# Mixer outputs stored by group, keys and values loaded before the last chunk is done, and the first gate computed inside the attention

## The chip, the cores and the metric

The kernel runs on the 8 cores of one Trainium2 chip. Each core has its own TensorE (PE), VectorE (DVE), ScalarE (ACT), GpSimd (POOL) and SyncE (SP, which here only issues DMAs). The metric is the device time of one launch, in microseconds of the slowest core. No data pass between cores: two cores share one sequence of the batch, both compute the keys of the whole sequence, and each computes the outputs of its own half.

## The reference

One transformer layer over x [4, 4096, 1024] and a memory [4, 256, 1024], cut to what matters:

```python
x = x + 0.5 * swiglu(rms_norm(x), w_gate, w_up, w_down)        # d_ff 2752
proj = rms_norm(x) @ w_in
c_q_in, c_kv_in, k_r, u = split(proj)                          # 384, 256, 64, 512
y_mla = causal attention, 4 heads, q and k from c_q_in, c_kv_in, k_r   # key width 128 + 64 rope, value 128
y_ssm = s5_mixer(u)            # complex diagonal scan over the sequence, 32 groups of 16 channels, 64 states
#   y = C x + D u ; g = gelu(y) ; out = g * sigmoid(g @ w_glu + b_glu)
x = x + concat(rms_norm(y_mla), rms_norm(y_ssm)) @ w_o
x = x + memory_cross_attention(rms_norm(x), mem)
x = x + 0.5 * swiglu(rms_norm(x), w_gate2, w_up2, w_down2)
```

## The kernel before, in words

The program of each core has three stages, written by functions `a_*`, `c_*` and `d_*`, one for each engine. Every engine runs its list in order; they meet in semaphore waits (`w.wait_ge(*w.at(...))`).

**Stage A** goes through the sequence in 8 chunks of 512 positions. A chunk is one pass of the first SwiGLU: 22 gate and up tiles (`gu`), then 8 down tiles (`down`). The projections that follow from it are side work of the next chunk's pass, at places that `post_sides` gives: normed rows (`hb2`), `kr`, `ckv`, `cq`, then `u` (the mixer's input, stored to `uD` by `st_u`), then keys, values and queries (`kn`, `v`, `q`, with `st_kn`, `st_v`, `st_q`). The last chunk (7) has no next pass, so `order_a` puts its side work bare at the end. `ends_a` lists what has to be done before stage C: among it `st_q`, the landing of the last query store.

**Stage C** is the causal attention, 160 blocks of 128 keys by up to 512 queries for two heads (`attention_blocks`): score matmuls, an exponential on ACT into `PT`, value matmuls. The 4 query groups m have 16, 32, 48 and 64 of the blocks; group m reads key chunks 0 to 2m+1. The mixer runs between blocks, by the table `mixer_sides`: for each of 4 channel groups c, from block `CB[c]`, items `z` (PE, from tile `U`), `scan` and `turn` (DVE), `y` (PE, from tiles `TZ` and `CA`), and DVE brings each of 8 `y` results from PSUM bank 7 to the tile `yev`. All side items share bank 7: an item waits until the one before it is read out. The input comes by a long way: `uD` is loaded to `un`, POOL transposes it to `ud` and stores it to `udD` with 16 DMAs (`rearrange_u`), and SP loads `U` with 16 DMAs (`load_first`), then `TZ` with 16 and `CA` (`load_second`). `store_y(c)` writes all 8 results of c with 64 DMAs of 16 KB, in pieces of 128 bytes; the DVE step of `y` of c+1 waits for the whole of it (`y_st`).

**Stage D** begins when `ends_c` is met, among it `ym` 3, the landing of the last normed attention output. For each of 4 groups of 512 positions it loads `yg` (`load_y`, 4 DMAs of 256 KB; the profile shows `yg` as `xqf`, whose memory it is), does the gate (`gelu`, `glu`, the norm `gsum`, `yn` into `ycat`), `wo`, the cross attention, and the second SwiGLU pass. The gate and the rest of group m+1 are side work of pass m (`pre_d`); those of group 0 stand bare at the stage's head. `gth`, `gb`, `gsq`, `rx` are small tiles of the gate; profile names of the last three are `qx`, `xsq` and `rx`.

## Time and profile before

| | |
|---|---|
| time, median of 3 runs | 2636.54 us (2636.41 to 2640.53) |
| profiled execution, its own time | 2632.64 us |
| span of its slowest core | 2631.1 us |
| busy PE, DVE, ACT, POOL | 83%, 40%, 35%, 9% of the span |
| attention, first score to last value matmul | about 1385 to 1832 us |

The span is the time from a core's first to its last instruction. A wait is time in which an engine stood idle until what is named released it. The granted clock is the share of TensorE's full speed (2.4 GHz) that the chip allowed; 0.5 is 1.2 GHz. The profile's DMA share is the mean busy share of 16 DMA engines.

### The profile page before, as it was taken

How to read it: one execution, taken by the hardware profiler on the slowest of the kernel's cores; microseconds unless marked ns; L12 is line 12 of the kernel's file. 1: busy time of each engine (PE TensorE's matmuls, PEld its weight loads, DVE VectorE, ACT ScalarE, POOL GpSimd, SP SyncE). 2: the span in 40 equal slices, each digit the busy share in tenths (PEclk: the TensorE clock that was granted, in tenths of full speed). 3: DMA queues.
4: the chain of work that ended last, by engine and by line, in shares of the span. 5: the costliest groups of instructions: out<-in, count | busy, mean ns of one | idle time of the engine just before them, and what ended most of it. 6: DMA issues, size and time to landing. Idle time of an engine off the chain costs nothing.

```text
span 2631.1 us, 30293 instructions; the slowest of 8 cores (2611.9 to 2631.1 us)
## 1 busy us (share of the span) xinstructions
PE 2174.1 (83%) x10132; PEld 921.0 (35%) x10132; DVE 1055.4 (40%) x2136; ACT 919.2 (35%) x1506; POOL 229.5 (9%) x341
## 2 busy tenths in 40 slices
PE   5869998998989989999846856758165999989997
PEld 2424443443433434444312212212022434434443
DVE  2113356465574644342432634522243343343421
ACT  2403353443434433332434323325133233342310
POOL 1101100000000000000004534100000000000000
PEclk9979999999999999999968878879578999999999
DMA  9999987765876768676428233111803335362352
GB/s 199 167 158 188 204 226 181 214 165 151 204 157 168 178 147 192 157 164 131 116 69 260 65 73 88 44 31 17 208 9 112 100 123 166 109 199 93 101 167 87
DMA packets 158920, 367.69 MB, mean 140 GB/s; under 512 B 62896, under 2 KB 78896, under 8 KB 156464
## 3 DMA queue, kind: packets, MB, share of 16 engines
q1 hardware_dynamic: 131040, 256.69, 33.8%
q0 software_dynamic: 27728, 109.07, 22.8%
q8 instruction: 84, 1.38, 0.2%
q14 instruction: 68, 0.56, 0.1%
HBM read 368.46 MB, written 84.53 MB: 172 GB/s over the span
## 4 chain that ended last, share of the span: by engine, by line
PE 61%; DVE 14%; ACT 7%; DMA 6%; SPq 5%; issue 5%; POOL 1%; DVEq 0%; ACTq 0%; POOLq 0%
PE ps L384 13%; PE ps L365 12%; PE ps L371 11%; SPq L1342 3%; PE ps L1790 2%; PE ps L592 2%; PE ps L1466 2%; PE ps L1433 2%; DMA wgu<-i_ffn_wgu 2%; DVE hs L956 2%; DVE hbf L949 1%; DMA wd<-i_ffn_wd 1%; DMA xqf<-yD 1%; PE ps L1470 1%; PE ps L1804 1%
## 5 line engine op out<-in xcount | busy, mean ns | idle before, releaser
L365 PE MATMUL ps<-hbf,wgu 128*128 128x512 bf16 x1408 | 338.8, 384 | 22.2 <-DVE act L407 7.5
L384 PE MATMUL ps<-act,wd 128*128 128x512 bf16 (+1 forms) x1408 | 326.2, 384 | 25.4 <-DMA wd<-i_ffn_wd 25.3
L371 PE MATMUL ps<-hbf,wgu 128*128 128x512 bf16 x1344 | 320.6, 382 | 0.0
L407 DVE TENSOR_TENSOR act<-ps,sil 128x512 bf16<-128x512 f32 (+1 forms) x176 | 121.5, 690 | 307.4 <-PE ps L371 173.1
L1558 ACT ACTIVATE PT<-ps 128x1024 bf16<-128x1024 f32 (+3 forms) x160 | 142.9, 895 | 269.9 <-PE ps L1445 269.8
L384 PEld LDWEIGHTS ps<-act,wd 128*128 128x128 bf16 (+1 forms) x1408 | 137.3, 99 | 213.3 <-issue 66.9
L365 PEld LDWEIGHTS ps<-hbf,wgu 128*128 128x128 bf16 x1408 | 138.7, 99 | 187.6 <-issue 34.2
L371 PEld LDWEIGHTS ps<-hbf,wgu 128*128 128x128 bf16 x1344 | 132.6, 99 | 161.8 <-issue 5.7
L365 PE MATMUL ps<-hbf_d,wgu_d 128*128 128x512 bf16 x704 | 169.7, 385 | 15.1 <-DVE hbf_d L1957 15.1
L395 ACT ACTIVATE sil<-ps 128x512 f32<-128x512 f32 (+1 forms) x176 | 104.8, 595 | 194.3 <-PE ps L365 176.8
L384 PE MATMUL ps<-act_d,wd_d 128*128 128x512 bf16 x704 | 160.1, 380 | 0.0
L371 PE MATMUL ps<-hbf_d,wgu_d 128*128 128x512 bf16 x672 | 160.1, 381 | 0.0
L407 DVE TENSOR_TENSOR act_d<-ps,sil_d 128x512 bf16<-128x512 f32 x88 | 60.8, 696 | 203.4 <-PE ps L371 163.7
L698 ACT ACTIVATE hs<-xs 128x512 bf16<-128x512 f32 x64 | 40.4, 631 | 290.2 <-DVE xs L412 290.2
L412 DVE SCALAR_TENSOR_TENSOR xs<-ps,xs 128x512 f32<-128x512 f32 x64 | 44.1, 690 | 179.8 <-PE ps L384 179.5
L1433 PE MATMUL ps<-Qa,Ka 128*128 128x512 bf16 (+3 forms) x320 | 92.2, 372 | 27.5 <-DMA Va<-VD 27.5
L365 PEld LDWEIGHTS ps<-hbf_d,wgu_d 128*128 128x128 bf16 x704 | 69.4, 99 | 101.3 <-issue 21.3
L384 PEld LDWEIGHTS ps<-act_d,wd_d 128*128 128x128 bf16 x704 | 67.6, 98 | 93.4 <-issue 17.8
L1875 ACT ACTIVATE hs_d<-xs_d 128x512 bf16<-128x512 f32 x64 | 40.4, 631 | 160.3 <-DVE xs_d L1945 160.3
L1466 PE MATMUL ps<-PT,Va 128*128 128x512 bf16 (+3 forms) x320 | 91.0, 365 | 5.9 <-ACT PT L1558 4.7
L371 PEld LDWEIGHTS ps<-hbf_d,wgu_d 128*128 128x128 bf16 x672 | 66.2, 99 | 80.9 <-issue 2.9
L1790 PE MATMUL ps<-ycat,w_o 128*128 128x512 bf16 x256 | 66.5, 412 | 27.0 <-DVE ycat L1934 27.0
(313 smaller groups left out, 2702.0 us busy)
## 6 DMA issues: line engine op xcount, KB each, us to landing
wgu<-wguB SPq DMA_DIRECT2D x116, 512.0 KB, 5.6
wgu_d<-wguB SPq DMA_DIRECT2D x84, 512.0 KB, 3.6
wd<-wdB SPq DMA_DIRECT2D x44, 704.0 KB, 5.3
wgu<-i_ffn_wgu POOLq DMA_DIRECT2D x52, 512.0 KB, 14.3
wd_d<-wdB SPq DMA_DIRECT2D x32, 704.0 KB, 4.2
xs<-i_xT SPq DMA_DIRECT2D x8, 2048.0 KB, 13.3
wd<-i_ffn_wd POOLq DMA_DIRECT2D x20, 704.0 KB, 8.7
wguB<-wgu SPq DMA_DIRECT2D x21, 512.0 KB, 10.2
```

The costliest lines, as they stand in the source:

```text
L365: i = e.matmul(pg, lhsT=wt[:, k, 0:128], rhs=F["hbf"][:, k, :], start=k == 0, stop=k == 7)
L371: i = e.matmul(pu, lhsT=wt[:, k, 128:256], rhs=F["hbf"][:, k, :], start=k == 0, stop=k == 7)
L384: i = e.matmul(P[d % 4], lhsT=F["wd"][0:fs, s, f, :], rhs=F["act"][0:fs, f, :], start=f == 0, stop=f == NF - 1)
L395: e.activation(out=F["sil"][0:fs, f % 2, :], in_=P[2 * f % 4][0:fs, :], func=AF.Silu).then_inc(*ACs.up("sil", p, f))
L407: e.tensor_tensor(out=F["act"][0:fs, f, :], in0=up, in1=F["sil"][0:fs, f % 2, :], op=ALU.mult).then_inc(*DVs.up("act", p, f))
L592: i = e.matmul(b, lhsT=w_in[:, k, o:o + 128], rhs=hs[:, k, :], start=k == 0, stop=k == 7)
L956: e.scalar_tensor_tensor(out=hs[:, k, :], in0=F["xs"][c % 2][:, k, :], scalar=cst("g_mix", k), in1=F["rstd"][:, :], op0=ALU.mult, op1=ALU. ...
L1342: e.dma_start(out=yD[c, :, :, m, t, k, :].rearrange("g h j -> h g j"), in_=yev[16 * k:16 * k + 16, :, t, 32 * m:32 * m + 32]).then_inc(*dm ...
L1433: e.matmul(P[b + z][:, c0:512], lhsT=Ka[:, kb // 4, 2 * hp + z, ks], rhs=Qa[:, m % 2, 2 * hp + z, c0:512], start=True, stop=False)
L1466: e.matmul(P[4 + z][:, c0:512], lhsT=Va[:, kb, h * 128:(h + 1) * 128], rhs=PT[:, s, z, c0:512], start=i == 0, stop=i == ln - 1)
L1558: e.activation(out=PT[:, n % 4, :, c0:512], in_=PS[:, b:b + 2, c0:512], func=AF.Exp, scale=SCALE).then_inc(*ACs.up("exp", n))
L1790: i = e.matmul(b, lhsT=w_o[:, k, d * 128:(d + 1) * 128], rhs=ycat[:, k, :], start=k == 0, stop=k == 7)
```

## The change

Seven edits:

1. `store_y` takes one group g: one DMA of 128 KB in pieces of 1 KB, and `y` of c+1 waits only for the store of its own group. For that `yD` is laid out otherwise, and `load_y` reads it with 8 DMAs for a group of positions, in pieces of 128 bytes, where it was 4 with pieces of 2 KB.
2. `Ka`, `KRa`, `Va` become tiles for each key chunk. Queries 0 and key chunks 0 to 3 are loaded when the last down tile is done (`down` 7, 7), the rest behind the first load of `un`.
3. PE, ACT and DVE no longer wait for `ends_a` ahead of stage C, only for the last down tile and for the PSUM banks that they need.
4. The last chunk projects `u` ahead of `kr`, `ckv`, `cq`.
5. The gate of group 0 (`gelu`, 4 `glu`, `tanh`, squares, `gsum`, `yn`) moves into the attention, from block `GB` = 142 on, by the table `gate_sides`. The tanh step is done in one piece, from a copy of bank 7 in `gth`.
6. `w_glu`, `w_o` and `w_xq` are loaded by POOL once `y` 3, 7 is stored, no longer after `ends_c`.
7. The tiles of stages C and D are allocated in another order, so that these overlaps use free memory.

```diff
@@ order_a, the last chunk
-    for f in range(NF):
+    for f in range(3):
         out += was.get(f, []) + gu.get(f, [])
+    out += was[3]
+    for f in list(range(9, 14)) + list(range(3, 9)) + list(range(14, NF)):
+        out += gu.get(f, [])
@@ pre_d
-    gu = {0: [("gelu", m)], 1: [("glu", m, 0), ("glu", m, 1)], 2: [("glu", m, 2), ("glu", m, 3)], 4: [("gsum", m), ("yn", m)]}
+    gu = {}
+    if m:
+        gu = {0: [("gelu", m)], 1: [("glu", m, 0), ("glu", m, 1)], 2: [("glu", m, 2), ("glu", m, 3)], 4: [("gsum", m), ("yn", m)]}
@@
+    return {GB: [("gelu", 0)], GB + 2: [("glu", 0, 0)], GB + 4: [("glu", 0, 1)], GB + 6: [("glu", 0, 2)], GB + 8: [("glu", 0, 3)],
+            GB + 9: [("tanh", 0)], GB + 11: [("gsq", 0)], GB + 13: [("gsum", 0)], GB + 15: [("yn", 0)]}
@@ c_sp
+        w.wait_ge(*w.at("down", 7, 7))
+        w.wait_ge(*w.at("st_own", 6))
+        w.wait_ge(*w.at("hb2", 6, 7))
+        load_q(e, w, 0)
+        for c in range(4):
+            load_kv(e, w, c)
+        load_q(e, w, 1)
         for k in ends_a:
             w.wait_ge(*w.at(*k))
-        load_q(e, w, 0)
...
+        load_un(e, w, 0)
...
+            for kind, c, g in MS.get(n - 1, []):
+                if kind == "y":
+                    store_y(e, w, c, g)
...
                 if c and n == CB[c] + 1:
                     load_second(e, w, c)
-                    store_y(e, w, c - 1)
...
+            if n == CB[3] + 16:
+                for c in range(3):
+                    load_y(e, w, 0, c)
+            if n == GB - 4:
+                load_y(e, w, 0, 3)
@@ store_y
-        w.wait_ge(*w.at("y", c, 7, "free"))
-        for m in range(4):
-            for k in range(8):
-                for t in range(2):
-                    e.dma_start(out=yD[c, :, :, m, t, k, :].rearrange("g h j -> h g j"),
-                                in_=yev[16 * k:16 * k + 16, :, t, 32 * m:32 * m + 32]).then_inc(*dma["y_out"].up("y_st", c))
+        w.wait_ge(*w.at("y", c, g, "free"))
+        e.dma_start(out=yD[c, :, g, :, :, :, :].rearrange("k h t m j -> k h (t m j)"),
+                    in_=yev[:, g, :, :].rearrange("p t x -> p (t x)")).then_inc(*dma["y_out%d" % g].up("y_st", c, g))
@@ c_pe, and alike in c_act (no wait) and c_dve (down 7, 7)
-        for k in ends_a:
-            w.wait_ge(*w.at(*k))
+        w.wait_ge(*w.at("res", 7, 7))
+        last_banks = BANK_ORDER[-4:]
@@ mixer_dve, y
-                w.wait_ge(*w.at("y_st", c - 1))
+                w.wait_ge(*w.at("y_st", c - 1, g))
@@ d_sp
         for k in ends_c:
             w.wait_ge(*w.at(*k))
-        load_y(e, w, 0)
         load_m(e, w, 0)
@@ load_y
-        for c in range(4):
-            e.dma_start(out=yg[:, c, :], in_=yD[c, :, :, m, :, :, :].rearrange("g h t k j -> (g h) (t k j)")).then_inc(*dma["yg_in"].up("yg", m))
+        for t in range(2):
+            e.dma_start(out=yg[:, c, 256 * t:256 * t + 256].rearrange("p (k j) -> p k j", k=8),
+                        in_=yD[c, :, :, :, t, m, :].rearrange("k g h j -> (g h) k j")).then_inc(*dma["yg_in"].up("yg", m))
```

SP at the attention's head, before (`Ka`, `KRa`, `Va` are the keys, their rope part and the values of one chunk; `un` is the mixer's input):

```order
L1417 DMA QRa<-QrD 128x2x256
L1302 DMA Ka<-KnD 128x2048
L1303 DMA KRa<-krD 128x1024
L1304 DMA Va<-VD 128x2048
...
L1334 DMA un<-uD 128x4096
...
L1308 DMA rots<-rotD 128x1024
L1349 DMA L1T<-L1D 128x2x1024
L1355 DMA U<-udD 16x2048 x16
```

The same place in the change (`Kt`, `KRt`, `Vt` are the new tiles; the wait for `ends_a` stands ahead of `un`):

```order
L1348 DMA Vt<-VD 128x2048
L1476 DMA Qa<-QnD 128x4x256
L1477 DMA QRa<-QrD 128x2x256
...
L1397 DMA un<-uD 128x4096
L1361 DMA rots<-rotD 128x1024
L1346 DMA Kt<-KnD 128x2048
L1347 DMA KRt<-krD 128x1024
...
L1409 DMA L1T<-L1D 128x2x1024
L1415 DMA U<-udD 16x2048 x16
```

Two key chunks and queries stood ahead of `un` and six chunks between `un` and `U`; now four chunks stand ahead of the wait that `un` is behind, two between `un` and `U`, and the last two behind `TZ`, `CA` and the second `un`.

ACT in the last 20 blocks and after them, before (`PT` is the exponential of a block, `xqf` the gelu, `gth` the tanh, `xsq` the squares):

```order
L1558 ACTIVATE PT<-ps 128x2x384
L1558 ACTIVATE PT<-ps 128x1024 x3
L1558 ACTIVATE PT<-ps 128x2x256
...
L549 ACTIVATE lnd<-ps,eps_t 128x512
L551 ACTIVATE lnd<-lnd 128x512
L1851 ACTIVATE xqf<-xqf 128x512 x4
L1859 ACTIVATE gth<-ps,hglu 128x512
L1863 ACTIVATE xsq<-xqf 128x512
```

The same in the change:

```order
L1621 ACTIVATE PT<-ps 128x1024 x2
L1753 ACTIVATE xqf<-xqf 128x512 x4
L1621 ACTIVATE PT<-ps 128x1024
L1621 ACTIVATE PT<-ps 128x2x256
...
L1621 ACTIVATE PT<-ps 128x1024 x3
L1757 ACTIVATE gth<-gth,hglu 128x512 x4
L1621 ACTIVATE PT<-ps 128x2x256
L1621 ACTIVATE PT<-ps 128x1024
L1761 ACTIVATE xsq<-xqf 128x512 x4
L1621 ACTIVATE PT<-ps 128x1024 x2
L561 ACTIVATE rx<-ps,eps_t 128x512
L563 ACTIVATE rx<-rx 128x512
```

Fourteen steps of ACT moved from behind the attention to between its last blocks, in four places.

## Rows read from the trace of the kernel before

**Rows 1.** The list of waits, PE, 1400 to 1850 us: total, times, longest.

```profile
PE ps L1504 <- DVE yev L1664: 67.5, 8, 28.2
...
PE ps L1517 <- DMA CA<-CAD: 1.7, 2, 1.3
```

**Rows 2.** Timelines of PE and SP: start, duration, engine, instructions [idle before <-releaser].

```profile
1515.91 0.63 PE L1504 MATMUL ps<-U,L1T 128*64 128x256 bf16 x8 [1.33 <-DVE yev L1664]
...
1522.64 33.73 SPq L1342 DMA_DIRECT2D yD<-yev  x64
...
1558.88 1.87 PE L1453 MATMUL ps<-ysq,ones_bf 128*128 128x512 bf16 x4 [25.56 <-DVE yev L1664]
...
1655.36 1.07 PE L1504 MATMUL ps<-U,L1T 128*64 128x256 bf16 x8 [28.25 <-DVE yev L1664]
...
1748.04 1.07 PE L1504 MATMUL ps<-U,L1T 128*64 128x256 bf16 x8 [26.75 <-DVE yev L1664]
```

**Rows 3.** Timelines of DVE, SP and PE at the attention's head.

```profile
1364.09 0.42 DVE L1049 TENSOR_TENSOR Qr<-qa,rt 64x256 bf16<-64x256 f32 x1
...
1368.97 0.37 SPq L1416 DMA_DIRECT2D Qa<-QnD  x1
...
1385.33 1.01 PE L1433 MATMUL ps<-Qa,Ka 128*128 128x512 bf16 x2 [27.47 <-DMA Va<-VD]
```

**Rows 4.** Timelines of SP, POOL and PE, the way of the mixer's first input.

```profile
1378.86 1.86 SPq L1334 DMA_DIRECT2D un<-uD  x1
...
1390.91 7.59 POOL L1386 COPY ud<-un 128x4096 bf16<-128x4096 bf16 x1 [24.80 <-DMA un<-uD]
1399.11 8.37 POOL L1390 DMA_DIRECT2D udD<-ud  x16 [0.61 <-POOL ud L1386]
...
1414.12 12.09 SPq L1355 DMA_DIRECT2D U<-udD  x16
...
1436.94 1.07 PE L1504 MATMUL ps<-U,L1T 128*64 128x256 bf16 x8 [16.26 <-DMA U<-udD]
```

**Rows 5.** DMA issues, 1500 to 1560 us: count, KB each, median us to landing.

```profile
un<-uD SPq DMA_DIRECT2D x1, 1024.0 KB, 6.1
```

**Rows 6.** Timeline of all engines between attention and stage D.

```profile
1849.62 1.76 SPq L1744 DMA_DIRECT2D xqf<-yD  x4
...
1875.20 1.28 ACT L1851 ACT_TABLE_LOAD   x1 [32.28 <-DMA xqf<-yD]
...
1894.92 8.80 DVE L1934 SCALAR_TENSOR_TENSOR ycat<-xqf,hglu,rx 128x512 bf16<-128x512 f32 x4 [5.63 <-ACT rx L551]
...
1903.97 6.28 PE L1790 MATMUL ps<-ycat,w_o 128*128 128x512 bf16 x16 [11.95 <-DVE ycat L1934]
```

**Rows 7.** Timeline of ACT in a run of full blocks.

```profile
1798.35 1.02 ACT L1558 ACTIVATE PT<-ps 128x1024 bf16<-128x1024 f32 x1 [0.71 <-PE ps L1445]
```

**Rows 8.** Stretches: us, busy PE, PEld, DVE, ACT, POOL (instructions), clock, DMA share, GB/s.

```profile
1536.00:1550.00 14.00, 0.00 (x0) 0.00 (x0) 0.00 (x0) 0.00 (x0) 0.00 (x0) 0.55 0.21 35
...
1515.00:1523.00 8.00, 7.09 (x42) 2.31 (x42) 6.82 (x8) 2.86 (x3) 7.44 (x3) 1.00 0.56 115
...
1854.00:1876.00 22.00, 0.00 (x0) 0.00 (x0) 0.00 (x0) 0.80 (x1) 0.00 (x0) 0.50 1.02 188
```

**Rows 9.** Timeline of SP, the mixer's second tables.

```profile
1514.66 7.42 SPq L1367 DMA_DIRECT2D TZ<-stripD  x16
```

**Rows 10.** Timelines of SP and ACT in stage D.

```profile
1993.35 2.35 SPq L1744 DMA_DIRECT2D xqf<-yD  x4
...
2003.27 1.28 ACT L1851 ACT_TABLE_LOAD   x1 [13.97 <-DMA xqf<-yD]
2004.57 2.19 ACT L1851 ACTIVATE xqf<-xqf 128x512 f32<-128x512 f32 x4
...
2158.84 1.97 SPq L1744 DMA_DIRECT2D xqf<-yD  x4
...
2173.78 2.19 ACT L1851 ACTIVATE xqf<-xqf 128x512 f32<-128x512 f32 x4
```

More of the change, by code:

```diff
@@ L42 @@
 CB = [20, 49, 78, 107]
+GB = 142
 class Events:
@@ L1478, in c_pe @@
                 mixer_pe(e, w, it)
+            for it in GS.get(n, []):
+                gate_pe(e, w, it)
         norm(3)
@@ L1575, in c_dve @@
     def c_dve(e, w):
-        for k in ends_a:
-            w.wait_ge(*w.at(*k))
+        w.wait_ge(*w.at("down", 7, 7))
         e.tensor_copy(out=tri[:, :], in_=cst("tri", 0, 128)).then_inc(*DVs.up())
@@ L1665, in mixer_dve @@
                                    op0=ALU.mult, op1=ALU.add).then_inc(*DVs.up(*it, "free"))
-    ends_c = [("ym", 3), ("ymn", 3), ("ynorm", 3, "r"), ("yss", 3), ("y_st", 3), ("turn", 3, 3), ("turns", 3, 3), ("y", 3, 7, "free")]
-    FA = dict(F)
-    Ds = contextlib.ExitStack()
-    ffn_tiles(Ds, "_d")
-    FD = dict(F)
-    w_o = sb(Ds, "w_o", [128, 8, 1024], BF16)
-    w_xq = sb(Ds, "w_xq", [128, 8, 512], BF16)
-    w_xo = sb(Ds, "w_xo", [128, 4, 1024], BF16)
-    ycat = sb(Ds, "ycat", [128, 8, 512], BF16)
@@ L1678, in emit, with gate_pe @@
-    w_glu = sb(Ds, "w_glu", [128, 4, 512], BF16)
-    hbx = F["hs"]
-    xqf = sb(Ds, "xqf", [128, 4, 512], F32)
-    yg = xqf
-    qx = sb(Ds, "qx", [128, 4, 512], BF16)
-    gb = qx
-    xsq = sb(Ds, "xsq", [128, 4, 512], BF16)
-    gsq = xsq
-    gth = sb(Ds, "gth", [128, 2, 512], F32)
-    xPT = sb(Ds, "xPT", [128, 4, 2, 512], BF16)
-    ox = sb(Ds, "ox", [128, 4, 512], BF16)
-    rx = sb(Ds, "rx", [128, 2, 512], F32)
-    Ds.close()
-    F.update(FA)
+    def gate_pe(e, w, it):
+        if it[0] == "glu":
+            d = it[2]
+            w.wait_ge(*w.at("gb", 0))
+            w.wait_ge(*w.at("w_glu"))
+            bank7_pe(w, it)
+            for k in range(4):
+                i = e.matmul(P[7], lhsT=w_glu[:, k, d * 128:(d + 1) * 128], rhs=gb[:, k, :], start=k == 0, stop=k == 3)
+            i.then_inc(*PEs.up(*it, "p"))
+        elif it[0] == "gsum":
+            w.wait_ge(*w.at("gsq", 0, 3))
+            bank7_pe(w, it)
+            for k in range(4):
+                i = e.matmul(P[7], lhsT=ones_bf[:, :], rhs=gsq[:, k, :], start=k == 0, stop=k == 3)
+            i.then_inc(*PEs.up(*it, "ss"))
@@ new lines, in gate_act @@
+    def gate_act(e, w, it):
+        if it[0] == "gelu":
+            w.wait_ge(*w.at("yg", 0))
+            for c in range(4):
+                e.activation(out=yg[:, c, :], in_=yg[:, c, :], func=AF.Gelu_apprx_tanh).then_inc(*ACs.up("gelu", 0, c))
+        elif it[0] == "tanh":
+            for d in range(4):
+                w.wait_ge(*w.at("glu", 0, d, "free"))
+                e.activation(out=gth[:, d, :], in_=gth[:, d, :], func=AF.Tanh, bias=hglu[:, d:d + 1], scale=0.5).then_inc(*ACs.up("gth", 0, d))
+        elif it[0] == "gsq":
+            for d in range(4):
+                w.wait_ge(*w.at("gm", 0, d))
+                e.activation(out=gsq[:, d, :], in_=yg[:, d, :], func=AF.Square, scale=0.5).then_inc(*ACs.up("gsq", 0, d))
+        elif it[0] == "gsum":
+            w.wait_ge(*w.at(*it, "ss"))
+            rsqrt_act(e, w, it, P[7], rx_write(w, it), 512)
@@ new lines, in gate_dve @@
+    def gate_dve(e, w, it):
+        if it[0] == "gelu":
+            for c in range(4):
+                w.wait_ge(*w.at("gelu", 0, c))
+                e.tensor_copy(out=gb[:, c, :], in_=yg[:, c, :]).then_inc(*DVs.up("gb", 0))
+        elif it[0] == "glu":
+            w.wait_ge(*w.at(*it, "p"))
+            e.tensor_copy(out=gth[:, it[2], :], in_=P[7]).then_inc(*DVs.up(*it, "free"))
+        elif it[0] == "tanh":
+            for d in range(4):
+                w.wait_ge(*w.at("gth", 0, d))
+                w.wait_ge(*w.at("gb", 0))
+                e.scalar_tensor_tensor(out=yg[:, d, :], in0=gth[:, d, :], scalar=1.0, in1=yg[:, d, :], op0=ALU.add, op1=ALU.mult
+                                       ).then_inc(*DVs.up("gm", 0, d))
+        elif it[0] == "yn":
+            yn_dve(e, w, 0)
@@ new lines, in yn_dve @@
+    def yn_dve(e, w, m):
+        kk = ("gsum", m)
+        w.wait_ge(*w.at(*kk, "r"))
+        if m:
+            w.wait_ge(*w.at("wo", m - 1, 7, "p"))
+        for d in range(4):
+            o = ycat[:, 4 + d, :].rearrange("p (j k) -> p k j", k=L)
+            e.scalar_tensor_tensor(out=o, in0=yg[:, d, :].rearrange("p (k j) -> p k j", k=L), scalar=hglu[:, 4 + d:5 + d],
+                                   in1=rx[:, rx_slot(kk)[0], :].rearrange("p (k j) -> p k j", k=L), op0=ALU.mult, op1=ALU.mult
+                                   ).then_inc(*DVs.up("yn", m))
+        ev.now[kk + ("read",)] = ev.now[("yn", m)]
@@ L1692, in emit @@
+    ends_c = [("yn", 0), ("ym", 3), ("ymn", 3), ("ynorm", 3, "r"), ("yss", 3), ("turn", 3, 3), ("turns", 3, 3), ("y", 3, 7, "free")] + [("y_st", 3, g) for g in range(8)]
     RX = {}
```

118 lines of the change are left out of this document (79 added, 39 removed).

## Prediction

> **What bounds the kernel now.** I read the page first: PE is busy 83% of the span, so what can be won is PE's idle time, and the page's slices put most of it in the attention and right after it. So the second view is the list of PE's waits over that stretch, and the third the timelines around each long one. Five places carry nearly all of it.
>
> Three are alike [rows 2]: PE stands 25.56, 28.25 and 26.75 us, each time released by DVE's read of a `y` result, 80.6 us together. DVE had been waiting for the 64 stores of the channel group before, which SP issues at half a microsecond each, 33.73 us in all, while no engine works and the DMA engines are 0.21 busy [rows 8]. It is the issue of many small DMAs that costs, not their bytes. The list of waits [rows 1] has the same releaser eight times; the five short ones are the ordinary turn of bank 7 and stay.
>
> The fourth is the attention's head. DVE ends the last query work at 1364.5, SP may start its loads at 1368.97, when the last query store has landed, and PE's first score is at 1385.33 after 27.47 us of idling [rows 3]. Then PE runs 20 blocks and stands again 16.26 us, to 1420.7 + 16.3 = 1436.94, for the mixer's first `U` [rows 4]. The fifth is the seam to stage D: the last attention output is stored and SP goes on at 1849.62, `yg` is there only at 1875.20, then come gate and `yn`, and the first `wo` matmul is at 1903.97 [rows 6].
>
> **The change part by part**, each price against the profiled execution (span 2631.1, own time 2632.64). The median of the runs is 3.9 us above that execution, so I add 3.9 at the end.
>
> **Stores by group.** A group's buffer is written again a whole channel group later, tens of microseconds after its one DMA. The three stalls go: 80.6 us. Behind a stall the clock is still low: the granted clock was 0.55 in one (1.2 GHz is 0.5) and the eight `z` matmuls after it took 1.07 us in place of 0.63 [rows 2, 8]. I put 1.5 us for each restart, an estimate from these two (bounds 0.4, the `z` alone, and 4), so 4.5. What is late next is the second tables: PE already waits 1.7 us for `CA` in two of the groups, at most 1.3 [rows 1]; SP now puts the store of `y` 7, about 1.7 us with DVE's read, ahead of the 16 `TZ` issues (7.42 us [rows 9]), so I add 1.7 twice, 3.4. Net 81.7 (bounds 74 and 90).
>
> **Attention's head.** Keys and queries are loaded behind the last down tile, some 70 us before they are used; the early loads meet only stage A's own last stores. PE's first masked score then waits for DVE's masks, at about 1365 in place of 1386: the block stream comes 21 us earlier and reaches `z` at 1420.7 - 21 = 1399.7. But `un` still waits for 1368.97. From there: landing of `un` 7 us (6.1 when quiet [rows 5], 12 before, behind 3 MB of keys [rows 4]); the copy 7.6; 0.6 and 8.4 for POOL's issues; 4 for the landing (6.6 before, 1407.5 to 1414.1); 16 issues of `U` 8 us (7.42 for as many `TZ` issues [rows 9], 12.09 before); 4 for the last to land (10.7 before). That is 1408.6, so PE still waits 9 us here and the first `z` comes 28.3 us earlier. Bounds: 37 if the chain got ahead of the blocks, 10 if every piece took what it took before. DVE, held while POOL copies, sits inside PE's 9 us. The new order of the last chunk changes no count: PE's 32 `u` matmuls stand ahead of `kr`, `ckv`, `cq` instead of filling the time in which ACT evacuates these, and the rope step on DVE now comes behind the `u` reads; I charge 1 us (bounds -1 and 3). Its store, landed early, releases nothing, as the wait is for the queries. Net 27.3.
>
> **The seam.** SP's first act in stage D becomes the load of `ycat` and `xs_d`, at 1849.6. 512 KB should land in 4 to 5 us; `wo` starts at 1854.3 in place of 1903.97: 49.7 us. `w_o` is loaded by then: POOL issues `w_glu`, `w_o`, `w_xq` (7.3 MB as f32) at about 1800, at the 188 GB/s of [rows 8] 39 us, done at 1839. `xs_d` lands at about 1861, when PE has four banks full: 1 us.
>
> Against it stands the gate in the last 18 blocks. In a full block ACT is busy 1.02 us and idle 0.71 [rows 7], and PE runs only one block of scores ahead, so a burst on ACT delays PE by its length less about 0.7. Gelu: table load 1.28, four steps 2.19 [rows 10], and a table load back 1.28, less 0.7: 4.0. Tanh: 2.2 and between none and two table loads, less 0.7: 1.5 to 4.1, I take 2.8. Squares 2.2 less 0.7: 1.5. Logarithm and exponential 1.3 with none to two loads: 0.6 to 3.2, I take 1.9. PE's own 20 matmuls: four took 1.87 at the low clock [rows 2], so about 4.5 at the full one. Two idles of some 4 us let the clock fall: 3. Sum 17.7 (bounds 8 and 24). `yn` holds DVE 8.8 us [rows 6] from about block 156, and three blocks of 1.5 us are left, so the last read-out and what follows comes 2 us later. `y` 3, 7 is read at 1797, stored by 1801, its `yg` part there at about 1805, where ACT asks at 1806: 1 us (0 to 4). Net 49.7 - 1 - 17.7 - 2 - 1 = 28.0.
>
> On the table loads the Trainium skill has another price (ScalarE: Activation LUTs, What ACT_TABLE_LOAD costs): 1.28 us for the load and 1.38 of draining with each. This trace has the load at 1.28 and the gelu starting 1.30 after it [rows 10], so no drain; by the page four loads would cost 5.5 us more.
>
> **Loads of `yg` in small pieces.** In stage D each of three loads is now 8 DMAs and 8192 pieces of 128 bytes, in place of 512 of 2 KB. Nothing in the trace reads such pieces. Below: the stores of the same pieces, 35 GB/s at share 0.21, are 12.3 ns of one engine each, 6.3 us for a load over 16. Above: loads with pieces of 256 and 512 bytes, 115 GB/s at 0.56, are 30 ns each [rows 8], 15.3 us. Group 1's load is on PE's path: issued 1993.35, landed 2003.27, ACT waiting [rows 10]; it grows by 2 to 9, I take 4, nearer the stores since the pieces are as short. Those of groups 2 and 3 have 15 us between issue (2158.84) and use (2173.78); with 9 to 18 us they cost 0 to 3.5 each, I take 1. Sum 6 (bounds 2 and 16).
>
> The skill speaks against this edit (DMA: Bandwidth & Descriptors, Specifications): under 512 bytes a transfer leaves line rate, with a read-modify-write. The 128-byte stores at 12.3 ns show no such thing beside 30 ns for pieces three times as long; the first rival below is what it would mean.
>
> **Sum**: 81.7 + 27.3 + 28.0 - 6 = 131.0 us. 2632.6 - 131.0 = 2501.6, and 3.9 more for the median: 2505.5.
>
> **The rivals.**
>
> *Small reads are dear.* If a piece of 128 bytes read costs 60 ns, twice the 30 of the longer ones, a load takes 31 us: 23 more for group 1, 17 for groups 2 and 3, and 5 in the attention, where ACT would stand with the exponentials behind it: 62 in place of 6, 2562. [...] Against: 30 ns for 384 bytes in the mean is already in line with bytes. Chance 0.05.
>
> *The same, to the other side.* It turns the change slower when three loads lose 137 us together: (137 + 10 + 15 + 15) / 3 = 59 us a load, 115 ns a piece, nearly four times the dearest row. 2640 or more. Chance 0.02.
>
> *The mixer's way stays slow.* `un` now meets key chunks 4 and 5 and `rots` behind it in the same queue. If each landing stays what it was, the head gives 9 in place of 27: 2524. Chance 0.10.
>
> *The gate comes too early.* Where `yg` or `w_glu` (10 us before, with seven loads beside it) lands late, ACT stands inside the attention with the exponentials behind it and each microsecond is PE's. 10 us late, and bursts at their upper bound: 2522. Chance 0.10.
>
> *Another wait behind the stalls.* `TZ` and `CA`, or POOL's next `ud`, were hidden by them. If a third of 80.6 comes back: 2532. Chance 0.06.
>
> *All goes well*, gate at its lower bound, chain ahead of the blocks: 2486. Chance 0.09.
>
> **How the numbers follow.** The forecast has 0.57, the cases named 0.42, and 0.01 is left for no change at all, for which I see no mechanism; about 0.2% is what a measurement of this kernel can tell from no change. 2505.5 is the likeliest. Low end 2481, the good case and 5 more; high end 2535, which takes in the three cases at 2522 to 2532. Outside are 0.08 above and about 0.05 below. Faster 0.96, same 0.01, slower 0.03.
>
> **What would show it.** No wait of DVE for `yD` stores. PE's first score near 1365 and first `z` near 1408, with 9 us of idling for `U`. First `wo` about 28 us nearer to the attention's last regular block than now, with ACT's four bursts between exponentials. The load of group 1 landing 14 us after its issue. I am wrong if PE stands long for `xqf` in stage D, if `z` waits as long as before, or if the attention has a new wait of over 5 us beside gelu's.

## The result, and the profile after

The changed kernel runs in **2541.8 us** (median of 2532.5, 2538.8, 2544.8 and 2774.4), beside 2637.2 for the kernel before on the same chip: a ratio of 0.962, 95% interval 0.960 to 0.963. It gained 95 us where I had forecast 131; the time lies 36 us above the forecast and 7 above the range. In some runs a pair of cores or a whole die drew its projections (the first 1300 us) out at a lower granted clock, as in the one at 2774.4, so the ratios leave such runs out and experiments are also compared by the stretches behind the projections' last down tile, where such runs agree with the others.

The page of after, its slowest core, shows PE busier than the 83% of before:

```profile
span 2530.9 us, 30189 instructions; the slowest of 8 cores (2495.6 to 2530.9 us)
PE 2176.9 (86%) x10132; PEld 921.3 (36%) x10132; DVE 1054.4 (42%) x2140; ACT 918.1 (36%) x1507; POOL 230.1 (9%) x341
```

The list of PE's waits of after, 1290 to 1960 us, same core (total, times, longest):

```profile
PE ps L1529 <- ACT PT L1621: 32.0, 13, 24.8
PE ps L1890 <- DVE qx L2035: 18.2, 1, 18.2
PE ps L1905 <- DMA ycat<-ymD: 15.8, 1, 15.8
PE ps L1513 <- ACT ysq L1610: 10.5, 1, 10.5
PE ps L1905 <- DVE xs_d L2051: 8.9, 1, 8.9
...
PE ps L1499 <- DVE away L1644: 6.3, 1, 6.3
PE ps L1569 <- DVE yev L1730: 5.7, 7, 1.4
...
PE ps L1582 <- DMA CA<-CAD: 3.6, 2, 2.0
```

The last two lines (from 1400 to 1850) answer to [rows 1]: the waits for a `y` result, 67.5 us with a longest of 28.2, have become 5.7 with a longest of 1.4, and those for `CA` 3.6 in place of 1.7. But the first line is new: PE waits 24.8 us in one piece for an exponential.

I cut PE's timeline of every core at the same matmuls and took the median over the 8 cores for each stretch (us). These are the numbers that the rest of the text compares. "Weights behind yg", "gate behind" and so on are experiments below.

| stretch of PE | before | after | weights behind yg | gate behind | stores only | four mends, 128 B writes |
|---|---|---|---|---|---|---|
| to the end of the last down tile | 1291.8 | 1299.0 | 1295.8 | 1295.3 | 1293.0 | 1303.3 |
| to the end of the projections | 68.2 | 71.4 | 71.7 | 71.9 | 68.6 | 67.8 |
| to the first mask matmul | 24.9 | 7.3 | 7.3 | 7.3 | 24.6 | 7.3 |
| to the first `z` | 47.9 | 38.2 | 37.2 | 37.8 | 47.2 | 37.8 |
| to `z` of channel group 1 | 78.6 | 67.5 | 68.1 | 68.6 | 78.5 | 68.2 |
| to `z` of 2 | 95.0 | 68.4 | 68.8 | 68.4 | 68.0 | 72.2 |
| to `z` of 3 | 93.0 | 67.4 | 67.2 | 67.5 | 67.2 | 69.5 |
| to the last `y` | 88.5 | 62.8 | 63.9 | 63.0 | 62.5 | 65.2 |
| to the attention's last value matmul | 36.8 | 65.0 | 50.2 | 36.8 | 36.8 | 50.5 |
| to the last norm sum | 7.2 | 10.5 | 10.5 | 7.2 | 7.2 | 10.5 |
| to the first `wo` | 62.2 | 15.8 | 15.3 | 39.0 | 75.7 | 14.9 |
| to stage D's first `gu` | 78.6 | 86.2 | 87.5 | 78.5 | 78.2 | 79.2 |
| to the end | 647.0 | 652.1 | 652.5 | 652.0 | 650.5 | 647.0 |

**The 24.8 us.** Timelines of SP, POOL, ACT and PE of after around it:

```profile
1691.40 0.99 SPq L1856 DMA_DIRECT2D xqf<-yD  x2
...
1691.90 0.62 POOL L1862 DMA_DIRECT2D w_glu<-i_w_glu  x1 [75.42 <-DMA yD<-yev]
1692.51 0.56 POOL L1863 DMA_DIRECT2D w_o<-i_w_o  x1
1693.05 0.56 POOL L1864 DMA_DIRECT2D w_xq<-i_w_xq  x1
...
1718.51 1.28 ACT L1753 ACT_TABLE_LOAD   x1 [20.96 <-DMA xqf<-yD]
1719.80 2.19 ACT L1753 ACTIVATE xqf<-xqf 128x512 f32<-128x512 f32 x4
1722.01 1.28 ACT L1621 ACT_TABLE_LOAD   x1
...
1724.47 1.01 PE L1529 MATMUL ps<-PT,Vt 128*128 128x512 bf16 x2 [24.79 <-ACT PT L1621]
```

The last store of `y` lands; in the same microsecond SP asks for the last quarter of `yg` (0.26 MB in pieces of 128 bytes) and POOL, released by the same store, for 3.5 MB of weights. `yg` is there at 1718.5, 27 us later; ACT, which came to its gelu at 1697.6, has stood there for 21 us with the exponentials behind it. What the DMA engines did, first by queue in 1690 to 1720, then in the stretch 1700 to 1710 (columns as in [rows 8]):

```profile
q0 software_dynamic: 432, 3.67, 74.0%
q1 hardware_dynamic: 2199, 0.38, 7.9%
...
1700.00:1710.00 10.00, 0.00 (x0) 0.00 (x0) 0.00 (x0) 0.00 (x0) 0.00 (x0) 0.67 0.98 157
```

The queues once more, in 1700 to 1710 alone:

```profile
q0 software_dynamic: 95, 1.56, 96.9%
q1 hardware_dynamic: 95, 0.01, 1.5%
```

The 432 packets of the weights took 74% of the engines' time and `yg`'s small ones 8%. From 1700 to 1710 the DMA engines were 0.98 busy and every other engine stood still. In these 10 us 95 packets of weights moved, nearly all of 16 KB, and 95 pieces of `yg` of 128 bytes: one for one.

The last quarter of `yg` is two DMAs, and only the second was late. The first was issued 0.5 us ahead of the weights and landed after 4.4 us (2.6 to 4.4 on the eight cores); the second, 0.1 us ahead of them, after 26.6 (20.6 to 26.6). By the DMA records of core 5, 1416 of the 2048 pieces had been read when the first packet of weights moved, at 1694.9, and the other 632 took 23 us.

The reads of the three earlier quarters, some 30 us before and alone, show what the same pieces cost when nothing is beside them:

```profile
1661.00:1667.00 6.00, 5.99 (x32) 1.74 (x31) 3.51 (x8) 3.64 (x5) 0.00 (x0) 1.00 0.81 135
```

The DMA records of these 6 us hold 5257 pieces of 128 bytes at 13.0 ns of an engine each (the rest is mostly 128 pieces of 1 KB, a store of `y`). The stores' pieces in the kernel before took 11.3 ns each between 1536 and 1550. So a piece read costs close to my lower bound of 12.3. The pieces are cheap; their turn beside large packets is not.

**The head.** SP, PE, POOL and PE again, of after:

```profile
1300.03 0.37 SPq L1476 DMA_DIRECT2D Qa<-QnD  x1
...
1371.17 1.04 PE L1493 MATMUL ps<-Qa,Kt 128*128 128x512 bf16 x2
1378.50 0.37 PE L1499 MATMUL ps<-below,tri 128*128 128x128 bf16 x2 [6.29 <-DVE away L1644]
...
1388.68 7.60 POOL L1446 COPY ud<-un 128x4096 bf16<-128x4096 bf16 x1 [9.19 <-DMA un<-uD]
...
1416.43 0.91 PE L1569 MATMUL ps<-U,L1T 128*64 128x256 bf16 x8 [3.63 <-DMA U<-udD]
```

Keys are loaded 70 us early, PE goes from the last projection into the first score without a pause and stands 6.3 us for the masks, and waits 3.6 us for `U`, where [rows 3, 4] had 27.47 and 16.26.

**The seam.** DVE, PE, SP, PE, DVE and PE of after:

```profile
1754.65 8.90 DVE L1790 SCALAR_TENSOR_TENSOR ycat<-xqf,hglu,rx 128x512 bf16<-128x512 f32 x4 [8.48 <-ACT rx L563]
...
1768.99 1.86 PE L1513 MATMUL ps<-ysq,ones_bf 128*128 128x512 bf16 x4 [10.53 <-ACT ysq L1610]
...
1778.86 0.60 SPq L1842 DMA_DIRECT2D ycat<-ymD  x1
1779.51 0.61 SPq L1845 DMA_DIRECT2D xs_d<-x1D  x1
...
1786.69 9.72 PE L1905 MATMUL ps<-ycat,w_o 128*128 128x512 bf16 x32 [15.84 <-DMA ycat<-ymD]
...
1804.44 2.48 DVE L2051 TENSOR_TENSOR xs_d<-ps,xs_d 128x512 f32<-128x512 f32 x4 [29.11 <-DMA xs_d<-x1D]
...
1805.28 8.97 PE L1905 MATMUL ps<-ycat,w_o 128*128 128x512 bf16 x32 [8.86 <-DVE xs_d L2051]
```

`wo` starts 7.8 us after `ycat`'s load is issued (I had 5), and 46 us nearer to the last norm sum than before. PE then fills its free banks and stands 8.9 us, as `xs_d` lands only 25 us after its issue.

### The profile page after: what moved, and what is told of

It reads as the page before. It is cut to its first block, busy times and chain, and to the rows that moved or that the text cites. A ratio compares the mean times of both kernels' runs of the same rounds, so it can differ in the third digit from the quotient of the medians.

```text
span 2530.9 us, 30189 instructions; the slowest of 8 cores (2495.6 to 2530.9 us)
## 1 busy us (share of the span) xinstructions
PE 2176.9 (86%) x10132; PEld 921.3 (36%) x10132; DVE 1054.4 (42%) x2140; ACT 918.1 (36%) x1507; POOL 230.1 (9%) x341
## 3 DMA queue, kind: packets, MB, share of 16 engines
q8 instruction: 84, 1.38, 0.2%
## 4 chain that ended last, share of the span: by engine, by line
PE 60%; DVE 15%; DMA 10%; ACT 7%; issue 4%; SPq 2%; POOL 1%; DVEq 0%; ACTq 0%; POOLq 0%
PE ps L396 14%; PE ps L377 12%; PE ps L383 11%; DMA wgu<-i_ffn_wgu 3%; PE ps L1905 2%; PE ps L606 2%; DMA wd<-i_ffn_wd 2%; PE ps L1529 2%; DVE hs L970 2%; PE ps L1493 2%; DMA xqf<-yD 1%; DMA wguB<-wgu 1%; PE ps L1919 1%; DVE hbf L963 1%; PE ps L1952 1%
## 5 line engine op out<-in xcount | busy, mean ns | idle before, releaser
L377 PE MATMUL ps<-hbf_d,wgu_d 128*128 128x512 bf16 x704 | 171.6, 388 | 14.8 <-DVE hbf_d L2063 14.8
L1529 PE MATMUL ps<-PT,Vt 128*128 128x512 bf16 (+3 forms) x320 | 90.8, 365 | 35.2 <-ACT PT L1621 32.0
L1905 PE MATMUL ps<-ycat,w_o 128*128 128x512 bf16 x256 | 68.7, 422 | 39.7 <-DMA ycat<-ymD 15.8
L1493 PE MATMUL ps<-Qa,Kt 128*128 128x512 bf16 (+3 forms) x320 | 92.0, 371 | 0.0
## 6 DMA issues: line engine op xcount, KB each, us to landing
wgu<-i_ffn_wgu POOLq DMA_DIRECT2D x52, 512.0 KB, 15.1
xs<-i_xT SPq DMA_DIRECT2D x8, 2048.0 KB, 13.4
```

The source lines that it names most:

```text
L377: i = e.matmul(pg, lhsT=wt[:, k, 0:128], rhs=F["hbf"][:, k, :], start=k == 0, stop=k == 7)
L1493: e.matmul(P[b + z][:, c0:512], lhsT=Kt[kb // 4][:, 2 * hp + z, ks], rhs=Qa[:, m % 2, 2 * hp + z, c0:512], start=True, stop=False)
L1529: e.matmul(P[4 + z][:, c0:512], lhsT=Vt[kb // 4][:, kb % 4, h * 128:(h + 1) * 128], rhs=PT[:, s, z, c0:512], start=i == 0, stop=i == ln - 1)
L1905: i = e.matmul(b, lhsT=w_o[:, k, d * 128:(d + 1) * 128], rhs=ycat[:, k, :], start=k == 0, stop=k == 7)
```

## The experiments

**1. The weights behind yg.** One wait, on POOL:

```diff
         e.dma_start(out=w_glu...)
+        w.wait_ge(*w.at("yg", 0))
         e.dma_start(out=w_o...)
         e.dma_start(out=w_xq...)
```

> The changed kernel with one more wait: POOL issues w_o and w_xq only when the last part of yg of group 0 has landed; w_glu goes out before it as it did. Theory (the gelu in the attention stands 15 to 21 us because its 2048 pieces of 128 bytes share the DMA engines with 7 MB of weights issued in the same microsecond): ACT's wait for yg falls from 15 to 21 us on each core to under 8, the last part of the attention (from the last y result to the last value matmul, 65.0 us in the middle core) to about 50, and the time by 10 to 15 us against the changed kernel. Rival (reads of 128-byte pieces are slow by themselves): the wait stays at 15 us or more and the time where it is. What is left of w_o may then be late for the first wo: up to 5 us back.

Measured: 2514.2 us, ratio 0.954 (0.953 to 0.956), 27.6 below after. Its DMA list (KB each, median us to landing) and ACT's timeline on core 5:

```profile
xqf<-yD SPq DMA_DIRECT2D x2, 128.0 KB, 4.3
...
1683.46 1.28 ACT L1753 ACT_TABLE_LOAD   x1 [0.39 <-DMA xqf<-yD]
```

The landing takes 4.3 us in place of 15.5 (each is the mean of two DMAs; the later one takes 6.1 in place of 26.6), ACT's wait 0.4 in place of 21, and PE's longest wait for `PT` 4.2. The stretch to the last value matmul falls by 14.8 (65.0 to 50.2). On the median core all that lies behind the last down tile falls from 1222.9 to 1202.9, and on the slowest from 1231.0 to 1217.6; the remaining 7 or more of the 27.6 lies outside these stretches, in the projections and between runs, which the edit doesn't touch. That is more than the 10 to 15 us expected; the stretch itself fell as expected.

**2. The gate behind the attention**, where it was, with all the rest of the change:

```diff
-    GS = gate_sides()
+    GS = {}
```

> The changed kernel with the gate of group 0 back behind the attention, with its loads early as in the change. Forecast of the prediction for the part that this undoes: inside the attention the gate costs about 20 us, outside it about 28 (gelu to the end of yn, 1876 to 1904 in the kernel before), so this kernel should be 8 us slower than the change if yg came in time. Theory (yg comes late and its wait stands in the attention): the attention's last part falls from 65 to 37 us, the gap from the last norm's sum to wo grows from 16 to about 40, and the whole is the same as the change within 6 us, or up to 8 faster. Rival (the late yg costs little and the bursts of ACT are the cost): same sum, but the first gelu waits for yg here too.

Measured: 2514.9 us, ratio 0.955 (0.953 to 0.956). The attention's end is that of before (36.8 and 7.2), the way to `wo` 39.0, and from `wo` to `gu` 78.5. So of the 46 us that the first `wo` gained, 23 come from asking for `yg` and the weights early and not from the gate's place. Against the change as it was made the gate behind the attention is 16.0 us shorter by these stretches (161.5 beside 177.5) and 27 in whole runs, where I had expected at most 8: `yg` is as late here (its later DMA lands after 21 to 27 us), but nothing waits for it. And moving the gate in, with `yg` on time, gains 23.7 at the seam (39.0 to 15.3) and pays 13.4 + 3.3 in the attention and 9.0 behind `wo`: 2 us lost by the stretches, and no difference in the whole time (2514.2 beside 2514.9).

**3. The stores by group alone**, in the kernel before (edit 1 and nothing else).

> The kernel before with edit 1 alone: one store for each y group, the wait for it by group, and yg read in 128-byte pieces. Theory: each of the three mixer groups c = 1 to 3 loses 26 us between its first z and the next one's (95, 93, 88 become 68, 67, 63), 78 to 80 us in all, the head of the attention and the seam stay as before, and stage D pays 3 to 6 us for the small reads: 2558 to 2566. Rival (part of what the change won between the z items comes from the early keys or the shifted loads): less than 70 us, above 2570.

Measured: 2582.0 us, ratio 0.981 (0.978 to 0.984), above the 2558 to 2566 expected. The three stalls go, 27.0, 25.8 and 26.0 us. But the way to the first `wo` grows from 62.2 to 75.7. In this kernel `yg` is read at the seam beside four loads of weights, and now in small pieces. Its DMA list there, and PE's wait:

```profile
w_o<-i_w_o POOLq DMA_DIRECT2D x1, 2048.0 KB, 19.7
w_xq<-i_w_xq POOLq DMA_DIRECT2D x1, 1024.0 KB, 25.2
...
xqf<-yD SPq DMA_DIRECT2D x5, 128.0 KB, 29.8
...
PE ps L1775 <- DVE qx L1920: 53.3, 1, 53.3
```

In the kernel before PE waited 36.0 us at this place (same core). The same loss as in the changed kernel, at another place, with no gate in the attention.

**4. Small writes in place of small reads**, the changed kernel with the layout of `yD` of before: two stores for each result in pieces of 128 bytes, `yg` read in pieces of 2 KB.

```diff
-    yD = dscr("yD", [4, 8, 8, 16, 2, 4, 32], F32)
+    yD = dscr("yD", [4, 8, 16, 4, 2, 8, 32], F32)
```

> The changed kernel with yD laid out as before: each y group is stored by two DMAs in 128-byte pieces, yg is read in 2 KB pieces by four DMAs. Theory (pieces of 128 bytes are cheap alone, 12.3 ns of an engine, but each waits its turn behind large pieces of the weights): 128 large pieces in place of 2048 small ones get their turn sooner, so ACT's wait for yg of group 0 falls from 15 to 21 us to under 10, stage D loses its 3 to 10 us of waits for yg, and the time falls by 10 to 20 us. Rival (the order of issue decides, not the size of the pieces): ACT's wait stays at 15 us, and only stage D gains 3 to 5.

Measured: ratio 0.955 (0.953 to 0.957), best run 2514.3. The weights are where the change put them, and yet PE's longest wait for `PT` is 4 to 5 us. Its DMA list and ACT's timeline, core 5, show the last quarter of `yg`, issued half a microsecond ahead of the 3.5 MB, landing in 5.9 us:

```profile
xqf<-yD SPq DMA_DIRECT2D x1, 256.0 KB, 5.9
...
1705.54 1.28 ACT L1754 ACT_TABLE_LOAD   x1 [0.23 <-DMA xqf<-yD]
```

This does not separate the size of the pieces from the time of issue. The quarter is one DMA here, all of it 0.5 us ahead of the weights, and 80 of its 128 pieces had been read when the first packet of weights moved (core 5). Nor do pieces of 2 KB always hold their own: in the kernel before, 1 MB of `yg` in such pieces beside the weights was there only 25.6 us after its issue ([rows 6]). What fits all three is the count of pieces still to be read when the packets of weights begin, as the turns go about one for one: 48 here, 337 in the kernel before (until the last of them 305 packets of weights moved), 632 in the changed kernel (384). A run with small pieces, all of them issued ahead of the weights, was not made.

The end of the program (median core) is 647.0 again, as before. The stretches between the `z` grow by 2 to 9, and that from `wo` to `gu` is 91.4 in place of 86.2.

**5. Both mends** (1 and 4).

> The changed kernel with two edits at once: POOL's loads of w_o and w_xq wait until yg of group 0 has landed, and the stores of the mixer's output are made in pieces of 128 bytes so that the reads of it are in pieces of 2 KB again (the layout of before). Each of the two alone took about 27 us off. Theory: both did it by the same means, yg of group 0 landing on time, so together they take off no more than one: the wait of PE for PT in the last group stays under 5 us, and what is left is the small change of the second edit (the end of the program 5 us shorter, the stretches between the mixer's chunks 2 to 3 us longer each), so 2510 to 2520 us. Rival: the two are independent costs, and together they give 2490 or less.

Measured: 2509.5, 2510.3 and 2523.6 us, on another chip than 1 and 4, about what was expected if they are not additive; each removes the same wait (the stretch to the last value matmul is 50.3, as in 1).

**6. A dose**: `w_o` issued where the change has it, only `w_xq` behind `yg`.

> A dose between the changed kernel and the one with both weights behind yg of group 0: only POOL's load of w_xq (1 MB) waits for yg, and that of w_o (2 MB) is issued where the change puts it. Theory: the small pieces of yg wait their turn at the DMA engines beside the large packets of the weights for as long as there are such packets, so with 2.5 MB beside them and not 3.5 the last yg lands sooner by two sevenths of the delay: the stretch from the mixer's last y matmul to the last pv matmul is 59 us (57 to 62) against 65.0 with both and 50.2 with neither, and the median 2526 to 2535. Rival: yg's pieces only ever share with the first of the two loads, which is served in order, and w_xq comes behind them anyway: then the stretch stays at 63 or more and the time at 2540.

Measured: ratio 0.958 (0.946 to 0.970), best run 2531.9, and the stretch to the last value matmul 61.2 (59.6 to 64.0 on seven cores, 50.3 on one). `yg` lands in 9.1 us (the mean of 2.7 and 15.6), ACT waits 9.9:

```profile
xqf<-yD SPq DMA_DIRECT2D x2, 128.0 KB, 9.1
...
1684.67 1.28 ACT L1753 ACT_TABLE_LOAD   x1 [9.86 <-DMA xqf<-yD]
```

Experiment 1 still has the 0.5 MB of `w_glu` beside `yg`. So 3.0 MB more cost the 14.8 us and 2.0 MB more 11.0, where two thirds would be 9.9. The delay grows with the bytes that are asked for beside it, and the rival (only the first load counts, 63 or more) falls.

**7. The last chunk in the old order**, on top of 1.

```diff
-    for f in list(range(9, 14)) + list(range(3, 9)) + list(range(14, NF)):
-        out += gu.get(f, [])
+    (as before: was.get(f) and gu.get(f) for f in range(NF))
```

> The changed kernel with POOL's loads of w_o and w_xq behind yg of group 0 (2514 alone), and the last chunk's projections in the order of before (the mixer's inputs last), while the early loading of keys stays. Theory: the new order costs the tail of the last chunk 3 us and starts the chain un, ud, U that much earlier; undone, the stretch from the end of the last down projection to the end of the projections falls from 71.7 to 68.5, and the stretch from there to the first scan z grows by 8 to 16 us with a wait of PE for U of 12 to 20 us; 2522 us (2518 to 2528). Rival: z does not wait for U by then in any order, and the time falls by the 3 us to 2511.

Measured: best run 2523.2. By stretches the last chunk's tail 68.6 in place of 71.7, and the way to the first `z` 37.1 in place of 37.2. My theory fell and its rival held. `U` is no later in the old order, since the chain starts when `ends_a` lets SP go, and that waits for the last query store in either order. PE's waits in this kernel, core 2, up to the second `z`:

```profile
PE ps L1496 <- DVE away L1641: 6.3, 1, 6.3
...
PE ps L1566 <- DMA U<-udD: 1.3, 1, 1.3
```

The edit "last chunk's mixer inputs ahead" costs 3 us and buys nothing.

**8. Keys and programs behind the end of the projections**, as before, on top of 1: four waits for `ends_a`.

> The changed kernel with POOL's loads of w_o and w_xq behind yg of group 0 (2514 alone), and the attention's programs of SP, PE, ScalarE and VectorE waiting for the end of the projections as before, so that queries and keys are loaded only then; the new order of the last chunk stays. Theory: PE stands still at the head for 25 to 28 us again, and the stretch from the end of the projections to the first mask matmul grows from 7 to 32 or less; of this some comes back since the chain of U now runs under it, so the two stretches up to z together grow by 15 to 27; 2529 to 2541. Rival: the early loads also slow the projections themselves (stage A was 3 to 7 us longer in every kernel that has them), in which case the time before the end of the projections falls by 3 to 7 and the sum is 2525 to 2535.

Measured by stretches: 25.7 to the first mask, 46.1 more to `z`, so 27.3 longer, and 5 more to the second `z`. PE's wait, core 5:

```profile
PE ps L1497 <- DMA Vt<-VD: 26.6, 1, 26.6
```

That is the whole 27.3 by which after beats before there, with the new order of the last chunk in place. The early loads don't slow the projections that run beside them: from the last down tile to the end of the projections both kernels take 71.7. The time up to the last down tile says nothing here, as in either kernel these loads are issued only behind it.

**9. w_xo behind xs_d**, on top of 1 (`w.wait_ge(*w.at("xr", 0))` ahead of its load).

> The changed kernel with POOL's loads of w_o and w_xq behind yg of group 0 (which alone ran at 2514), and its load of w_xo behind the landing of xs_d of group 0 as well. Theory: at the seam the 1 MB of w_xo takes its share of the DMA engines from ymD's read into ycat and from x1D's read into xs_d, so both come sooner without it: PE's wait for ycat falls from 13 to about 10 us, the wait for xs_d (5.6 on core 5) goes, and the stretch from the first wo matmul to the first gu matmul falls from 87 back to 79; 2504 us. Rival: xs_d is late because its load is issued late, or because the eight loads of wgu_d crowd it; then the stretch stays at 85 or more and the time at 2512 to 2516. Another rival: w_xo is then late for the xo matmuls, which would show as a wait for w_xo before them.

Measured: best run 2515.5; the stretch from `wo` to `gu` 82.3 in place of 87.5, on single cores 78.8 to 88.9. The direction is right, the size 5.2 us where I expected 8.5, and the best run is no shorter than those of 1.

**10, 11, 12. The mends together.** Three mends are 1, 7 and 9; the fourth sets SP's loads of `wgu_d` (six of 0.5 MB ahead of the first pass, not the eight that the expectation counts) behind `xs_d` as well, and with them all that SP issues later:

```diff
         load_m(e, w, 0)
+        w.wait_ge(*w.at("xr", 0))
         for i in range(NS):
             load_wgu(e, w, 1, i)
```

> Three edits that each took time off alone, in one kernel: w_o and w_xq behind yg of group 0, w_xo behind xs_d of group 0, and the last chunk's projections in the order of before. By the stretches they are independent: 2514.2 less 3.1 (the last chunk's tail, 71.7 to 68.6) less 5 (from the first wo to the first gu, 87.5 to 82) gives 2506 (2503 to 2510). Rival: the chain of un, ud and U is late again in some cores and PE waits for U, which gives back 8 us: 2514.

> The kernel with three mends, and SP's eight loads of wgu_d (0.5 MB each) behind the landing of xs_d of group 0 too. Theory: xs_d (2 MB) is late because some 7 MB are asked for together with it; alone behind ycat it lands in 8 to 11 us and not in 14 to 20, PE's wait for it (0.8 to 7 us by core) goes, and the stretch from wo to gu is 79 on every core; 2503 us. Rival: the FFN's weights are then late for the first gu matmuls, or the load of xs_d is bound by its own queue and no faster; then 2506 or more.

> The kernel with three mends, but with group 0's gate computed behind the attention, where it was before the change (its reads of yg stay early). It asks what the gate's place is worth once yg, xs_d and the order are mended. Theory by the stretches: in the attention the gate costs 13.7 in the last group and 3.3 at the last norm and saves 23.7 at the seam, and with xs_d on time it loses at most 3 between wo and gu; so this kernel is 3 us (0 to 6) slower than the one with three mends: 2509. Rival, my prediction's numbers for the gate: it would be slower by 10 or more (2516).

Measured by stretches. With three mends: last chunk 68.6, no late `U` (36.8), `wo` to `gu` 84.4 (78.8 to 87.1). With four: 79.2, on every core between 77.5 and 79.7. The DMA lists of 1 (core 5) and of the four mends (core 1):

```profile
xs_d<-x1D SPq DMA_DIRECT2D x1, 2048.0 KB, 17.7
```

```profile
xs_d<-x1D SPq DMA_DIRECT2D x1, 2048.0 KB, 10.5
```

With the gate behind the attention, from the last `y` to the first `gu`: 36.8 + 7.2 + 39.0 + 78.5 = 161.5, beside 50.9 + 10.5 + 15.1 + 79.2 = 155.7 for the four mends. (The kernel with the gate behind has three mends; the fourth has little to give there, as its 78.5 is what the kernel before took.) The gate's place is worth 5.8 us once everything that it reads, and everything behind it, is on time; 1 with three mends (51.0 + 10.5 + 14.9 + 84.4 = 160.8), less than I expected. In the change as it was made it costs 16.0 (experiment 2).

**13, 14. The four mends timed**, alone and with the 128-byte writes of 4.

> The kernel with four mends as before, whose stretches behind the last down projection are on record, timed again in whole runs, since the projections of that run were drawn out on two of its four pairs of cores and its whole time says nothing. Theory: the sum by stretches holds: 2514.2 less 3.1 (old order) less 8.3 (from wo to gu, 87.5 to 79.2) = 2503 us (2498 to 2507), a ratio of 0.950 to before. Rival: the slowest core is another one in each run, for its own reasons, and takes back what the median core gains: 2510, no better than any single mend.

> The kernel with four mends (w_o and w_xq behind yg, w_xo and the wgu_d loads behind xs_d, the last chunk in the old order) and the mixer's stores in pieces of 128 bytes, its reads in 2 KB. By the stretches of the two kernels that had this layout: the end of the program 5 us shorter (647 against 652), the stretches from the first scan to the last y 1, 2, 2 and 1 us longer; so 1 us (-2 to 4) below the same kernel without it: 2501 us. Rival: the stores' small pieces come in the way of the next chunk's keys' and mixer's loads and cost as much as in the first kernel that had them alone (8, 2, 2, 2): 2508.

Measured: the four mends 2491.0, 2503.7, 2504.1 and 2507.4 us, ratio 0.947 (0.940 to 0.954); so the sum by stretches (2503) holds in whole runs. With small writes **2491.2, 2491.4 and 2494.0**, ratio 0.944 (0.937 to 0.951). It is the best version, by the ratios 47 us below the changed kernel. I had expected a gain of 1 us from the small writes. Between the medians it is 12, but the two intervals overlap and one run without them took 2491.0, so its size is not shown. By stretches it is the slowest core that gains: all behind its last down tile takes 1197.3 in place of 1203.8, on the median core 1189.0 beside 1187.1. ACT's waits in stage D, on core 0 of after and on core 6 of the last kernel:

```profile
ACT L1966 <- DMA xqf<-yD: 19.4, 2, 14.6
```

```profile
ACT L1965 <- DMA xqf<-yD: 11.7, 1, 11.7
```

With small reads group 1's load costs 3 us more on every core, and on some cores that of a later group is late as well (4.85 us on this one, with PE's wait for the gate at 22.0 in all). The stretch to the end is then 650 to 668 us on nearly every core, where with 2 KB reads it is 646.7 to 648.4. The median core sees 4 to 5 us, the slowest 10 to 21.

## Why the prediction was wrong

**The step that failed** is the one on `yg`'s last quarter: "its `yg` part there at about 1805, where ACT asks at 1806: 1 us (0 to 4)". It came 27 us after its issue, and cost 14.8 us on the median core (experiment 1) and 20 in the slowest, not 1. I priced the small pieces by themselves, which was nearly right (13.0 ns each for 12.3), and the weights by themselves, at [rows 8]'s rate (as 7.3 MB, their size as f32 in memory; the profile counts 3.67 MB for them as bf16); I didn't let the two take turns on the same DMA engines, though I had both at the same microsecond, released by one store. The rival "the gate comes too early" named the wait, without this cause, and put its lateness at 10 us; ACT waited 14.7 to 21.0. Experiments 1 and 6 show the cause by taking weights away from beside it, and 3 shows a like loss at another place; 4 changes the size of the pieces and the time of issue at once.

**By stretches**, predicted against measured (before to after, medians):

| step | predicted | measured |
|---|---|---|
| three stalls | -81.7 | -77.9 |
| `z` 0 to `z` 1 | 0 | -11.1 |
| head, without the order | -28.3 | -27.3 |
| new order of the last chunk | +1 | +3.2 |
| first `wo` earlier | -49.7 | -46.4 |
| gate, `yn`, `yg` in the attention | +20.7 | +31.5 |
| `xs_d` late | +1 | +7.6 |
| small reads in stage D | +6 | +5.1 |
| projections | 0 | +7.2 |
| sum | -131.0 | -108.1 |

That is 22.9 of the 36.3 us. Another 8 lie between the medians of the stretches and the slowest core, whose own execution took 2532.5, 100.2 below that of before. Another 5 are the distance from this execution to the median (9.3, where I added 3.9).

- *Stalls*: right in place and size. Each gave 25.6 to 26.6 for 27.2 predicted, and experiment 3 shows them alone.
- *Head*: right, 27.3, and the chain's way came out somewhat shorter than composed: from the issue of `un` to `z` 34.3 us for 39.6, with the copy at 7.60. `z` is at 1416 where I had 1408.6, since on this core `un` is issued 13.1 us later than in [rows 4]'s base of 1368.97, as its projections end later. PE waits 3.6 for `U` in place of 9.
- *The 11 us up to the second `z`* are a reading that I had wrong. I took the six short waits for a `y` result in [rows 1] for the ordinary turn of bank 7. They sum to 12.5 us, and one of them is 7.7 long (7.4 to 8.1 on the eight cores), between the first and the second `z`. In seven of the eight cores of the changed kernel it is gone and the granted clock of the stretch is 0.90 to 0.97 in place of 0.84 to 0.87; on the eighth it is 6.9, and the stretch takes 77.5 as before. The stores alone keep the stretch (78.5, experiment 3); with the early keys and the old order it is 67.9 (experiment 7), without the early keys 73.2 (67.9 to 78.0, experiment 8). So the early keys take part in it; how is not shown.
- *New order*: sized at 1 with bounds -1 and 3; 3.2, and undone 3.1 come back. That it releases nothing, as the wait is for the queries, stood in the prediction, and experiment 7 bears it out.
- *Gate*: with `yg` on time it costs 13.4 + 3.3 = 16.7, where I had 17.7 + 2. The 3 us that I had in it for a falling clock stood on no row; the granted clock of the stretch is 0.93 in experiment 1, where before has 1.00 (medians of the cores), and what that costs by itself is not shown. The gelu has its two table loads, tanh none, the logarithm one, so one fewer than my middle. The table load takes 1.28 and the gelu starts 1.29 behind it, so here too no draining is seen; by the Trainium skill (ScalarE: Activation LUTs, What ACT_TABLE_LOAD costs) each load would have cost 1.38 more. The trace decides against it.
- *`xs_d`*: the mechanism was named, the size was not. With some 8.6 MB asked for together, 2 MB take 25 us to land. The third and the fourth mend take 8.3 of the stretch away (87.5 to 79.2), the fourth alone 5.2 (84.4 to 79.2).
- *Small reads*: 5.1 for 6 on the median core; on the slowest core 13, and up to 21 in experiment 3, above my upper bound of 16. Group 1's load landed 10.4 to 13.5 us after its issue, where I had 14. Under 512 bytes the Trainium skill (DMA: Bandwidth & Descriptors, Specifications) has a transfer leave line rate. The trace agrees in kind: the small reads alone moved 135 GB/s at a share of 0.81, and the larger packets at the seam 244 at 0.88 (1779 to 1805 us). By my estimate from these two that is 167 beside 277 GB/s at a full share; the greater loss here comes from company.
- *The rivals*: small reads dear and the mixer's way slow didn't happen; nor did another wait behind the stalls: the list of waits has 2.0 us as its longest for `CA`, and the two together cost 1.9 more than before, where I had 3.4.

**Still open**: the projections of after took 7 us longer than before in the profiled execution (1299.0), while kernels with the same program there took 1293 to 1296. The loads of the change are issued only behind that tile, and I take it for scatter between runs, without having shown that. Why some cores lose 4 to 20 us in stage D with small reads and others 3 isn't settled either.
